# An encoder layer on one core: norm and rotation of queries and keys moved into the input projections, memory panels first

**Profile.** One profiled execution on the slowest core, in us unless ns is written; L12 is line 12 of the kernel. 1 busy time (PEld: TensorE's weight loads), 2 busy tenths in 40 slices (PEclk: granted clock), 3 DMA queues, 4 the chain that ended last, 5 costly groups with the idle time before them and its releaser, 6 DMA issues. The chain is left out here.

```text
span 2288.6 us, 30101 instructions
## 1 busy us (share of the span) xinstructions
PE 2062.8 (90%) x10720; PEld 1736.2 (76%) x10720; DVE 1326.5 (58%) x1795; ACT 600.9 (26%) x1143; POOL 295.1 (13%) x239
## 2 busy tenths in 40 slices
PE   4999999987871899858699979999999999999997
PEld 3887888875651899847588868888888888888885
DVE  6562211117885688757442546667676676675766
ACT  5111111102651666635011322211112112121110
POOL 2000000002654756522000000000000000000000
PEclk7999999999985899979899989999999999999998
DMA  5322222223213011021630120100101101001002
GB/s 173 106 83 85 83 83 88 83 89 107 69 65 104 29 38 46 29 82 61 230 123 32 42 82 28 56 28 27 55 27 41 42 27 55 27 27 55 27 9 92
DMA packets 107882, 150.84 MB, mean 66 GB/s; under 512 B 8352, under 2 KB 67616, under 8 KB 107808
## 3 DMA queue, kind: packets, MB, share of 16 engines
q1 hardware_dynamic: 81472, 107.97, 15.2%
q10 hardware_dynamic: 26336, 41.89, 5.2%
HBM read 113.66 MB, written 36.18 MB: 65 GB/s over the span
## 5 line engine op out<-in xcount | busy, mean ns | idle before, releaser
L2361 PE MATMUL ff_proj<-h_hi,ff_uhi 128*128 128x512 f32 (+1 forms) x1056 | 374.7, 355 | 10.4 <-DVE ff_ulo L2274 10.4
L2361 PE MATMUL ff_proj<-h_lo,ff_uhi 128*128 128x512 f32 (+1 forms) x1056 | 374.6, 355 | 0.0
L2361 PE MATMUL ff_proj<-h_hi,ff_ulo 128*128 128x512 f32 (+1 forms) x1056 | 374.2, 354 | 0.0
L2320 DVE TENSOR_TENSOR x<-x,ff_proj 128x512 f32<-128x512 f32 x264 | 181.5, 687 | 185.4 <-PE ff_proj L2381 183.0
L2361 PEld LDWEIGHTS ff_proj<-h_hi,ff_uhi 128*128 128x128 f32 x1056 | 200.2, 190 | 39.6 <-DVE ff_ulo L2274 10.8
L2361 PEld LDWEIGHTS ff_proj<-h_lo,ff_uhi 128*128 128x128 f32 x1056 | 200.2, 190 | 28.5
L2361 PEld LDWEIGHTS ff_proj<-h_hi,ff_ulo 128*128 128x128 f32 x1056 | 200.1, 189 | 27.9
L415 PE MATMUL pj_bank<-pj_whi,act_hi 128*128 128x512 f32 x464 | 180.7, 390 | 0.0
L415 PE MATMUL pj_bank<-pj_wlo,act_hi 128*128 128x512 f32 x464 | 180.5, 389 | 0.0
L415 PE MATMUL pj_bank<-pj_whi,act_lo 128*128 128x512 f32 x464 | 180.5, 389 | 0.0
L326 DVE CAST pj_whi<-pj_raw 128x1024 fp32r<-128x1024 f32 x36 | 24.9, 691 | 207.3 <-PE pj_bank L415 178.0
(11 more groups left out here) (280 smaller groups left out, 4204.6 us busy)
## 6 DMA issues: line engine op xcount, KB each, us to landing
ff_rawu<-w_up SPq DMA_DIRECT2D x44, 512.0 KB, 4.9
pj_raw<-w_in SPq DMA_DIRECT2D x28, 512.0 KB, 4.1
scratch_proj<-pj_stage ACTq DMA_DIRECT2D x50, 256.0 KB, 2.0
ff_rawd<-w_down SPq DMA_DIRECT2D x22, 512.0 KB, 3.5
wo_raw<-w_out SPq DMA_DIRECT2D x16, 512.0 KB, 4.2
n_x<-tokens SPq DMA_DIRECT2D x14, 512.0 KB, 4.5
wo_mix<-scratch_mix ACTq DMA_DIRECT2D x9, 640.0 KB, 3.8
sb_xc<-scratch_xbc_tiles SPq DMA_DIRECT2D x10, 512.0 KB, 3.3
```

The costliest lines, as they stand in the source:

```text
L2320: nc.vector.tensor_tensor(v, v, ring(g), ALU.add).then_inc(added, 1)
L2361: m = nc.tensor.matmul(proj[:, g, t0:t0 + n], U[w][:, s, k, g], X[x][:, k, t0:t0 + n], start=(k == 0 and r == 0), stop=(k == KC - 1 and r ...
```

**Old kernel.**

- three runs, median (lowest to highest): 2290.49 us (2288.3 to 2293.81)
- the profiled execution's own time: 2290.82 us
- its span, first to last instruction: 2288.6 us
- mean granted clock of TensorE: 0.952 of full speed
- busy: PE, DVE, ACT, POOL: 2062.8, 1326.5, 600.9, 295.1 us

**Task.**

```python
h = rms_norm(x, norm1_w)
proj = h @ w_in                                   # 1024 -> 3600 columns
q, k, v, z, xbc, dt_raw, mq = jnp.split(proj, np.cumsum(sizes).tolist(), axis=-1)
q = rope(rms_norm(q.reshape(b, s, 16, 64), q_norm_w), pos)
k = rope(rms_norm(k.reshape(b, s, 4, 64), k_norm_w), pos)
attn_out = windowed_gqa(q, k, v, attn_sink)       # |i-j| <= 128, a sink per head
ssm_out = ssd_bidirectional(z, xbc, dt_raw, ...)
mkv = rms_norm(mem, mem_norm_w) @ w_mem_kv        # 256 memory tokens per sequence
mk = rms_norm(mkv[..., :512].reshape(b, m, 4, 128), mk_norm_w)
mq = rms_norm(mq.reshape(b, s, 4, 128), mq_norm_w)
mem_out = memory_attention(mq, mk, mv)
x = x + jnp.concatenate([attn_out, ssm_out, mem_out], axis=-1) @ w_out
# then an FFN with a width-3 convolution, of inner width 2816
```

**Modification.** In `projections` the two memory panels come right after the narrow product, values first; the five token panels follow. Queries, keys, memory keys and memory queries no longer go straight from the bank to the store. For each tile ScalarE reads the bank twice, once squared and once plain (`heads_out`); VectorE sums the squares and, for queries and keys, makes the crossed products and adds them (`prepare`); GpSimd multiplies by the table or the weight and makes the power; VectorE multiplies by it (`finish`, one tile later), and ScalarE stores the result (`store_heads`, two tiles later). Keys are written to DRAM doubled, in a tensor of their own. The buffers for this and the tables (`hd_pieces`) take the place of the memory's activations in SBUF, which are therefore allocated apart; the tables are loaded and made when the last memory panel has been multiplied. Weights are split piece by piece between the tiles. Attention and memory attention load finished queries and keys, and keep only transposes and high and low parts.

```diff
-    Z_PANEL = 3
+    FIRST_TOKEN_PANEL = 4
+    KV = HKV * DH
...
+        memory_tokens.release()
+        pieces = memory_tokens.reuse("hd_pieces", [P, 2 * KC, PW])
...
+        panels = [("mv", NMT), ("mk", NMT), ("q", NT), ("q", NT), ("kv", NT), ("z", NT), ("mq", NT)]
...
-            with sp.Fori(0, NPAN) as m:
-                load(m + 2, w_in_v, ds(m * PW, PW))
-            for n in range(2):
-                load(NPAN + 2 + n, w_mem_v, slice(n * PW, (n + 1) * PW))
+            load(2, w_mem_v, slice(PW, 2 * PW))
+            load(3, w_mem_v, slice(0, PW))
+            for m in range(NPAN):
+                load(FIRST_TOKEN_PANEL + m, w_in_v, slice(m * PW, (m + 1) * PW))
...
+            def prepare(g, kind, t, e):
+                h, d = head_shape(kind)
+                dve.wait_ge(squared, e + 1)
+                if e >= 2:
+                    dve.wait_ge(mse_done, e - 1)
+                v.reduce_sum(ss[e % 2][:, 0:h], heads_of(h_sq[e % 2][:, 0:h * d], d), AX.X).then_inc(reduced, 1)
+                if e in rope_order:
+                    r = rope_order[e]
+                    src = heads_of(h_raw[e % 3][:, 0:h * d], d)
+                    dst = heads_of(h_b[:, 0:h * d], d)
+                    sn = table_row(sin_q if kind == "q" else sin_k, t)
+                    dve.wait_ge(copied, g + 1)
+                    dve.wait_ge(tables_made, 4)
+                    if r > 0:
+                        dve.wait_ge(rotated, r)
+                    for a in (0, 32):
+                        v.tensor_tensor(dst[:, :, a:a + 32], src[:, :, 32 - a:64 - a],
+                                        bc(sn[:, :, a:a + 32], [P, h, 32]), ALU.mult).then_inc(crossed, 1)
+                    dve.wait_ge(crossed, 2 * r + 2)
+                    dve.wait_ge(weighted, e + 1)
+                    c = h_c[e % 2][:, 0:h * d]
+                    v.tensor_tensor(c, c, h_b[:, 0:h * d], ALU.add).then_inc(rotated, 1)
...
+            def finish(kind, e):
+                h, d = head_shape(kind)
+                dve.wait_ge(rstd_done, e + 1)
+                dve.wait_ge(weighted, e + 1)
+                if e in rope_order:
+                    dve.wait_ge(rotated, rope_order[e] + 1)
+                if e >= 3:
+                    dve.wait_ge(out_stored[e % 3], 16 * (e // 3))
+                src = heads_of(h_c[e % 2][:, 0:h * d], d)
+                factor = bc(rstd[e % 2][:, 0:h].unsqueeze(2), [P, h, d])
+                if kind == "kv":
+                    twice = h_out[e % 3].rearrange("p (h a d) -> p h a d", h=h, a=2)
+                    v.tensor_tensor(twice[:, :, 0], src, factor, ALU.mult)
+                    v.tensor_tensor(twice[:, :, 1], src, factor, ALU.mult).then_inc(head_done, 1)
+                else:
+                    v.tensor_tensor(heads_of(h_out[e % 3], d), src, factor, ALU.mult).then_inc(head_done, 1)
...
-            split(3, 1, DT0)
-            split(4, 0, TOK0 + NT)
...
+            split(3, DT0)
+            split(4, MEM0 + NMT)
+            step_sizes()
+            pending = None
+            for g, n, kind, t, e, u in groups:
+                last = t == (NMT if kind in ("mv", "mk") else NT) - 1
+                if kind == "mk" and t == 0:
+                    for q in range(2):
+                        split_piece(5, q, TOK0)
+                    tables()
+                if kind == "mk" and t in (1, 2):
+                    split_piece(5, t + 1)
+                if n in (5, 6, 7) and t == 0:
+                    for q in range(2):
+                        split_piece(n + 1, q, TOK0 + NT * (n - FIRST_TOKEN_PANEL))
+                if n in (5, 6, 7) and t in (1, 2):
+                    split_piece(n + 1, t + 1)
+                if e is not None:
+                    prepare(g, kind, t, e)
+                    if pending is not None:
+                        finish(*pending)
+                    pending = (kind, e)
+                    if last and kind != "mk":
+                        finish(*pending)
+                        pending = None
+                if n == 5 and t == 3:
+                    decays()
+                if n == 5 and last:
+                    decays_last()
...
+            token_panel(2, NMT, MX, MEM0)
...
+            token_panel(3, NMT, MX, MEM0 + NMT)
+            token_panel(4, NT, X, TOK0)
...
+                pool.wait_ge(copied, g + 1)
+                if kind in ("q", "kv"):
+                    pool.wait_ge(tables_made, 4)
+                if e >= 2:
+                    pool.wait_ge(head_done, e - 1)
+                p_.tensor_tensor(heads_of(h_c[e % 2][:, 0:h * d], d), heads_of(h_raw[e % 3][:, 0:h * d], d),
+                                 bc(w, [P, h, d]), ALU.mult).then_inc(weighted, 1)
+                pool.wait_ge(reduced, e + 1)
+                if e > 0:
+                    pool.wait_ge(rstd_done, e)
+                p_.tensor_tensor(mse[:, 0:h], ss[e % 2][:, 0:h], eps[:, 0:h], ALU.add).then_inc(mse_done, 1)
+                pool.wait_ge(mse_done, e + 1)
+                p_.tensor_tensor(rstd[e % 2][:, 0:h], mse[:, 0:h], half_[:, 0:h], ALU.pow).then_inc(rstd_done, 1)
...
+            def heads_out(g, kind, e):
+                h, d = head_shape(kind)
+                w = h * d
+                if e >= 2:
+                    act.wait_ge(reduced, e - 1)
+                a.activation(h_sq[e % 2][:, 0:w], bank[:, g % BANKS, 0:w], ACT.Square, scale=d ** -0.5
+                             ).then_inc(squared, 1)
+                if e >= 3:
+                    act.wait_ge(head_done, e - 2)
+                a.activation(h_raw[e % 3][:, 0:w], bank[:, g % BANKS, 0:w], ACT.Copy).then_inc(copied, 1)
...
+            def store_heads(kind, n, t, e):
+                act.wait_ge(head_done, e + 1)
+                r = slice(t * P, (t + 1) * P)
+                if kind == "mk":
+                    dst = mem_proj[r, 0:PW]
+                elif kind == "kv":
+                    dst = k_twice[r, :]
+                else:
+                    c = n - FIRST_TOKEN_PANEL
+                    dst = proj[r, c * PW:(c + 1) * PW]
+                act.dma_start(dst, h_out[e % 3]).then_inc(out_stored[e % 3], 16)
...
+                if kind == "mk" and t == 0:
+                    act.wait_ge(sz_loaded, 64)
+                    a.activation(a_neg[:, :, :], a_log[:, :, :], ACT.Exp).then_inc(exps, 1)
+                    act.wait_ge(want_exp, 1)
+                    a.activation(v4[:, :, :], v3[:, :, :], ACT.Exp).then_inc(exps, 1)
+                    act.wait_ge(multiplied, TOK0)
+                    rows_load()
+                act.wait_ge(multiplied, g + 1)
+                if u is not None:
+                    stage_out(g, kind, t, u, e is None)
+                if e is not None:
+                    heads_out(g, kind, e)
+                    waiting.append((kind, n, t, e))
+                    if len(waiting) > 2:
+                        store_heads(*waiting.pop(0))
+                elif kind == "z" and waiting:
+                    store_heads(*waiting.pop(0))
...
+            keys(0)
+            sp.dma_start(ident[:, :], ident_dram).then_inc(S["const"], 16)
+            sp.dma_start(q_raw[:, 0], proj[0:P, 0:1024]).then_inc(q_loaded[0], 16)
+            keys(1)
+            keys(2)
+            sp.dma_start(sinkb[:, :], sink.broadcast_to([P, HQ])).then_inc(S["const"], 16)
...
-                    sp.wait_ge(S["qrot"], t - 1)
-                    sp.wait_ge(S["qss"], t - 1)
+                    sp.wait_ge(S["qlo"], t - 1)
...
+                g.tensor_tensor(q_two[:, :, 1].bitcast(F32R), q_raw[:, s], q_two[:, :, 0],
...
-                    if h == 0 and not last:
-                        square(act, t + 1, 1 - s)
                     if h in (7, 8) and not zero:
                         output_evac(t - 1, h - 7, o_unit_no(t, h - 7))
                     if h == 4 and not last:
-                        high(act, t + 1)
+                        high(act, t + 1, 1 - s)
...
-                    if h == 1 and not last:
-                        reduce(t + 1, 1 - s)
...
-            pe.wait_ge(S["const"], 16 * 9)
+            pe.wait_ge(S["const"], 16 * 2)
             for t in range(NT):
-                pe.wait_ge(S["ktwice"], 1 + sum(t >= t0 for t0, _ in KEY_PARTS[1:]))
+                pe.wait_ge(k_loaded[sum(t >= t0 for t0, _ in KEY_PARTS[1:])], 16)
...
-                if not is_last(t, 2):
-                    queries(t + 2)
...
-                pe.wait_ge(S["kn"], 3 + k // MT)
+                pe.wait_ge(k_loaded[k // MT], 16)
...
-                pe.wait_ge(S["qn"], t + 1)
+            def q_t(t, s):
+                pe.wait_ge(q_loaded[s], loaded(t, s))
```

544 lines of the change are left out of this document (227 added, 317 removed).

**Outcome.** Faster: a run takes 2.4% less time than it did.

The changed kernel takes 2235.1 us, the median of four runs (2231.9 to 2240.4), against 2290.7 in the same session: a ratio of 0.976, 95% interval 0.9747 to 0.9776. Five more runs in a later session gave 2240.7 (0.978, interval 0.9757 to 0.9805). The forecast was 2239.

What follows compares the result with a forecast made beforehand. The prediction took TensorE, busy 90% of the span, as the bound, with holes where preparation stands between loads and transposes. Its terms summed to -52.0 us, from 2290.8 to 2238.8, so 2239 us; range 2227 to 2257.

Steps and rivals of the forecast that it cites:

- (1): Projections: splitting the next panel's weights on VectorE fits beside the memory panels, so TensorE doesn't stall; 0 us.
- (3): Projections: each tile's preparation round on GpSimd, VectorE and ScalarE stays under TensorE's 5.44 us; 0 us, other bound +10.
- rival 2: Projections: powers exclude VectorE too, or rows and tables land late; up to 13 us TensorE idle, 2249 us; chance 0.10.
- (2): Projections: preparation starts late, but free banks cover it; 0 us, with 12 us of slack at the first query bank.
- (4): End of projections: the last tile's preparation now stands before its store; +4.1 us, bounds 3 and 6.
- Attention's start: Before attention's first score: TensorE starts earlier once preparation is gone, -23.0 us, and fewer copies and casts, -1.5 us.
- Attention's loop: Attention's tiles: without VectorE's sum of squares and the waits around it, -12 us (7 to 14).
- Memory: Memory attention: earlier first query transpose -13.1 us, earlier first exponential -1.5, loop -5 (1 to 8).
- The bounds: Whole kernel: the forecast's own bounds on its time, 2228 to 2250 us.
- Rival 4: Projections: tiles don't overlap, so preparation becomes the bound at 7.55 us a tile over 40 tiles; +72 us, 2311; chance 0.05.
- Rival 1: Attention's start: the transfer takes the place of the removed arithmetic; 11 us back, 2250 us; chance 0.13.
- Rival 3: The loops: no gain, since TensorE's own pace is the bound; 17 us less gain, 2256 us; chance 0.08.

Runs made afterwards that it cites:

- two_powers: The changed kernel with GpSimd's power computed one extra time for each tile in the projections, result unused: 2240.6 us, ratio 0.978 to the kernel before.
- three_powers: The changed kernel with GpSimd's power computed three times for each tile in the projections, two results unused: 2274.3 us, ratio 0.992 to the kernel before.
- order_only: The kernel before with only the new panel order and the memory activations' new place, no early preparation, both attentions old: 2292.2 us, ratio 1.0015.
- changed_again: The changed kernel itself, unmodified, run again for a second profile: 2240.7 us.
- sink_first: The changed kernel with the load of the sink's row issued ahead of attention's keys instead of behind them: 2228.4 us, ratio 0.9746 to the kernel before.
- sink_first_z_last: The changed kernel with the sink's load ahead of the keys and the memory's queries projected before the z panel: 2222.7 us, ratio 0.9713 to the kernel before.

**Why the prediction was right.**

Most mechanisms were those of the forecast, and the 2239 us lie 4 above the first session's median and 2 below the second's. That closeness is partly luck, since errors of opposite sign met. Over all profiles the loop of attention gained 5.8 us more than forecast and the memory attention 2.6 more (98.4 to 76.2 us, -22.2 for -19.6); attention's start gained 3.3 less, the memory's matmuls cost 1.4, and the SSM stage perhaps up to 5. Term by term:

- **(1) and (3), weights and round: 0 forecast, 0 found.** TensorE has no idle. A round was estimated at 3.3 to 4.4 us and ran at 3.84. VectorE's product at 273.05 beside the power at 272.57 took 0.69 us, as the four table products had shown, so powers don't exclude VectorE here and rival 2 falls; two products do exclude each other (1.77 us at 297.54). The rule of the Trainium skill (SBUF — State Buffer, "Who interferes with whom") makes no exception for the power, which reads SBUF like the product: the trace agrees with it for products and not for the power.
- **(2), slack: 12 us forecast for the first query bank, 10.6 found; the tightest bank, two tiles earlier, had 8.** The last load had landed by 243.09, some 10 us after its issue (14 were allowed), but VectorE then made the tables, 3.72 us, ahead of the first tile's sum, for which ScalarE's third square waited. two_powers shows that the slack was real, three_powers that it ends.
- **A term that was missing: +1.4 us**, the memory's matmuls at 397 ns. Nothing in the trace of before could show it, as all activations lay in one tensor there.
- **(4), tail: 4.1 forecast, 4.44 found.** The power of 4 columns took 1.01 us for the 1.0 worked out.
- **Attention's start: -23.0 forecast, -21.7 found in the first pair of profiles, from the first issue on.** TensorE started 13.5 us after the first issue, not 12.2. The window of 717 to 729 shows a mean of 337 GB/s, not the 379 of the earlier trace rows that was taken; by my estimate that is 1.0 of the 1.3 us (3.1 MB in 9.2 us instead of 8.2). (The list of signs in the prediction said 15 to 16 us; that contradicts its own sum of 12.2 and was a slip of mine.) Averaged over the four profiles with the old start and the eight with the new order of loads, first issue to first score fell from 46.9 to 25.7, 21.2 us for 24.5 forecast: the profile of before had an unusually long start, 49.1.
- **Attention's loop: -12 forecast, -20.2 found, the term that was mis-sized.** Over the profiles (four and seven) it is 236.3 to 218.6, -17.8. Tiles 2 to 9 give 13.4, within the bounds of 7 to 14; the rest, 4.3, is the first tile with its lower clock, which the prediction didn't look at. And the working was half wrong where its number was right: the 0.88 us a tile was put on the sum, which by itself costs 0.24. It needs the wait for ScalarE's square ahead of it, the 0.56 us that stand in the sum's own row.
- **Memory: -14.6 forecast for the start and -14.6 found; the loop -7.5 for -5**, inside its bounds of 1 to 8. The clock may have a part in it again, how large isn't shown: before, the stretch of 1032 to 1036 us ran at 0.59 of full clock, while after the change the clock stays at 1.00 from 976 to 992.
- **What gives it back: the SSM stage.** No instruction of it changed. It took 205.1 us in the one profile of the kernel before and 206.1 to 216.1, on average 211.2, in the thirteen with the new order. Its length goes with the granted clock: the mean over the stage was 0.87 and 0.90 in the two shortest (205.1 and 206.1 us) and 0.82 to 0.83 in the three longest (215.4 to 216.1). The other stages' average gain over these profiles is 55 us, the runs gain 50 to 55, which leaves 0 to 5 us for it. Whether the change causes this I can't settle, with one profile of before. order_only is slower by 3.9 us by the medians, 0.5 to 6.2 by its interval, and the matmuls account for 1.4; that leans to a small cost and doesn't show one.
- **The bounds.** The upper one, 2250, is not what the terms' bounds add up to: with the sink's late landing they give 2265, without it 2254. The lower ones do add up, to 2228 or 2229. Rival 4 counted 40 tiles; with the memory's keys there are 44.

Rival 1 had a seed of truth: a transfer is indeed the bound of attention's start, and moving one issue gave 6 us. Rival 3 is refuted by the tiles' spacing, rival 4 by the reads 3.84 us apart; three_powers shows what TensorE's waits look like when the round is longer than its own.

**What to carry to other kernels.**

Preparation that stands between a load and a transpose is worth moving under a stage where TensorE is full, as long as the helper engines' round per tile stays below TensorE's and the last tile of that stage isn't one that needs it. Price an instruction together with the wait that stands ahead of it on its engine: 1.2 us of VectorE cost 0.2 by itself and 0.8 behind a wait of 0.5. A total that comes out right doesn't prove its terms: in three_powers and in the forecast itself, errors cancelled. Put the small row that everybody waits for ahead of the megabytes, not behind.

**What was not expected of the hardware.**

- The same matmul of 128x512 took 397 ns with its stationary operand in a tensor of its own at the far end of SBUF and 389 in the tensor of the tokens.
- The granted clock at attention's start differs between executions of one program: the first tile took 15.8 or 18.3 us in the changed kernel. Where the clock stayed up, TensorE had been busy for 1.9 and 2.6 of 4 us from 736 to 744. In changed_again, where the stage begins 7.7 us later, it was busy for 3.3 of 4 us from 740 to 744 and for 2.7 in the window in which the clock fell (744 to 748). So TensorE was not the less busy one where the clock fell, and I found nothing that it did before that tells the two apart.
- An 8 KB row landed 11.0 us after its issue behind the keys' 2.6 MB and the first queries, and 3.3 and 2.7 us after it at the head of the queue (sink_first and sink_first_z_last).
